# Sparse attention of a four-layer block on one core: index weights and values projected with the weights stationary, the keys' squares ahead of pooling, the pairs in another order

**Trace summary.** How to read it: one execution, slowest core, us unless ns; L and a number is a source line. 1 busy time by engine, 2 the same in 40 slices (tenths; PEclk the granted TensorE clock), 3 DMA queues, 4 the chain that set the end, 5 groups by cost and what they waited for, 6 DMA issues and landing times.

```text
span 1321.7 us, 21020 instructions
## 1 busy us (share of the span) xinstructions
PE 1233.7 (93%) x8609; PEld 1134.3 (86%) x8609; DVE 793.8 (60%) x1253; ACT 617.5 (47%) x962; POOL 120.5 (9%) x159
## 2 busy tenths in 40 slices
PE   3899999998989899999999879999999989999998
PEld 2889998876788899887789659999989977999997
DVE  7887987654586354455557546555555555655554
ACT  2557623433456354555444265344354655543442
POOL 0200000032030000012105020000000343000000
PEclk9989999998989899999999799999999999999999
DMA  9996779501647446422442324555555333455552
GB/s 330 300 304 191 255 245 297 192 1 62 192 145 237 146 149 206 127 96 96 136 128 73 117 89 145 192 191 182 180 181 160 116 108 107 149 187 180 181 187 95
DMA packets 164959, 219.93 MB, mean 166 GB/s; under 512 B 5884, under 2 KB 135840, under 8 KB 164864
## 3 DMA queue, kind: packets, MB, share of 16 engines
q1 hardware_dynamic: 163840, 216.69, 50.6%
q0 software_dynamic: 1024, 1.90, 0.5%
HBM read 217.53 MB, written 1.05 MB: 165 GB/s over the span
## 4 chain that ended last, share of the span: by engine, by line
PE 74%; DVE 12%; ACT 6%; DMA 5%; issue 2%; SPq 0%; POOL 0%; ACTq 0%; DVEq 0%
PE ps L662 11%; PE ps L663 11%; PE ps L666 11%; PE ps L725 5%; PE ps L726 5%; PE ps L730 5%; DMA raw_weights<-in_a_w_in 4%; DVE w_lo L1673 4%; PE ps L698 3%; PE ps L699 3%; PE ps L703 3%; DVE acc L1755 2%; ACT w_hi L1322 1%; PE ps L923 1%; PE ps L958 1%
## 5 line engine op out<-in xcount | busy, mean ns | idle before, releaser
L1673 DVE TENSOR_TENSOR w_lo<-raw_weights,w_hi 128x1024 fp32r<-128x1024 f32 x348 | 426.9, 1237 | 287.0 <-ACT w_hi L1322 285.7
L1322 ACT ACTIVATE w_hi<-raw_weights 128x1024 fp32r<-128x1024 f32 x348 | 362.0, 1053 | 393.9 <-PE ps L730 101.7
L662 PE MATMUL ps<-act_hi,w_hi 128*128 128x256 f32 x1616 | 405.2, 288 | 5.1 <-ACT w_hi L1322 5.0
L663 PE MATMUL ps<-act_lo,w_hi 128*128 128x256 f32 x1616 | 398.0, 284 | 0.0
L662 PEld LDWEIGHTS ps<-act_hi,w_hi 128*128 128x128 f32 x1616 | 310.9, 192 | 13.5 <-issue 10.5
L663 PEld LDWEIGHTS ps<-act_lo,w_hi 128*128 128x128 f32 x1616 | 311.2, 193 | 2.8 <-issue 2.2
L666 PE MATMUL ps<-act_hi,w_lo 128*128 128x256 f32 x1616 | 228.2, 284 | 2.8 <-DVE w_lo L1673 2.8
L666 PEld LDWEIGHTS ps<-act_hi,w_lo 128*128 128x128 f32 x1616 | 209.6, 193 | 3.6 <-DVE w_lo L1673 3.6
L725 PE MATMUL ps<-w_hi,act_hi 128*128 128x512 f32 x328 | 132.5, 404 | 10.1 <-POOL act_lo L531 4.2
L726 PE MATMUL ps<-w_hi,act_lo 128*128 128x512 f32 x328 | 130.1, 397 | 0.0
L730 PE MATMUL ps<-w_lo,act_hi 128*128 128x512 f32 x328 | 90.1, 394 | 0.1
(11 more groups left out here) (264 smaller groups left out, 1441.4 us busy)
## 6 DMA issues: line engine op xcount, KB each, us to landing
raw_weights<-in_ffn_w SPq DMA_DIRECT2D x66, 1024.0 KB, 5.1
raw_weights<-in_a_w_in SPq DMA_DIRECT2D x32, 1024.0 KB, 6.2
raw_weights<-in_mod_w SPq DMA_DIRECT2D x24, 1024.0 KB, 5.6
raw_weights<-in_kv_w SPq DMA_DIRECT2D x16, 1024.0 KB, 5.7
raw_weights<-in_b_w_in SPq DMA_DIRECT2D x16, 1024.0 KB, 5.5
raw_weights<-in_od_w_qkv SPq DMA_DIRECT2D x12, 1024.0 KB, 5.2
raw_weights<-in_kv_mod_w SPq DMA_DIRECT2D x8, 1024.0 KB, 5.4
raw_weights<-in_a_w_out SPq DMA_DIRECT2D x8, 1024.0 KB, 5.1
```

Of the source, the lines that this page charges most:

```text
L662: pe.matmul(dst, wh[:, k, :], act_hi[:, base + k, :], start=(k == 0), stop=False)
L663: pe.matmul(dst, wh[:, k, :], act_lo[:, base + k, :], start=False, stop=False)
L1322: act.activation(half_view(w_hi, s), HALVES[s][2], ACT.Copy).then_inc(hi_done, 1)
L1673: dve.tensor_tensor(half_view(w_lo, s), HALVES[s][2], half_view(w_hi, s).bitcast(F32), ALU.subtract).then_inc(lo_done, 1)
```

**Starting point.**

- median of 3 runs: 1318.49 us (1314.9 to 1359.22)
- the profiled execution's own time: 1323.47 us
- its span in the trace: 1321.7 us
- TensorE busy: 1233.7 us, 93%
- VectorE busy: 793.8 us, 60%
- ScalarE busy: 617.5 us, 47%
- GpSimd busy: 120.5 us, 9%
- transfers: 219.93 MB, mean 166 GB/s
- the sparse stage, from the first index projection to the feed-forward after it: 677.6 to 799.1 us

**Reference program.**

```
proj = h @ w_in            # q 512 | k 128 | v 128 | qi 256 | ki 64 | wi 4 | u 512
q, k = rms_norm(q per head), rms_norm(k per head)        # 8 query heads, 2 key heads of 64
rel   = relu(einsum('bthd,bsd->bths', qi, ki))           # 4 index heads
score = einsum('bths,bth->bts', rel, wi) * IDX_SCALE     # then causal
_, sel = top_k(score, 64)                                # 64 keys for each query
p = softmax(q . k[sel] * 64**-0.5);  attn = p . v[sel]
pooled = (moving means of u over 2, 4, 8, 16 tokens - u) @ pool_w * pool_scale
x = x + concatenate([attn, pooled]) @ w_out              # w_out is 1024 x 1024
```

**Change tried.** It has four parts. (1) The index weights: their four columns are repeated 32 times to fill a half of 128 columns, so `features` can take them; ScalarE copies four rows of the result to `ev_w_rows`, TensorE turns them in two transposes ahead of the index products, and ScalarE copies them to `w_idx`. (2) The values also go through `features`, then by a copy on ScalarE, two transposes and a second copy. (3) The keys' sums of squares and ScalarE's step on them stand ahead of the pooling products. (4) The pairs: chunk 7 moves from between logits 2 and values 1 to after turn 3, chunks 0 and 1 one place forward, turn 2 ahead of logits 3; on VectorE the second pooled pair's split stands ahead of the first scaling and of the second maxima, and the first two conversions of that stretch stand otherwise. The pieces of the output weights are cut anew to match (`EV_OUT`), two of them with rows that lie apart, and in `choose` the low parts fall in other rounds.

```diff
+EV_OUT = [(4, 5), (6, 0), (1, 7), (2, 3)]
-    pieces += [("ev_out", n) for n in (2, 3, 0, 1)]
+    pieces += [("ev_out", n) for n in range(4)]
...
+            if kind == "ev_out":
+                first, second = EV_OUT[piece[1]]
+                for j in (0, 1) if first < second else (1, 0):
+                    add_half(n, by_k(slot(n), 2)[:, j, :], lambda v: v)
...
-                add_half(n, w[:, :, 64:68], lambda v: by_k(v[:, 0:KD * 4]))
+                src = w[:, :, 64:68].rearrange("p k (a n) -> p k a n", a=1)
+                add_half(n, src.to_broadcast([P, KD, 32, 4]),
+                         lambda v: v.rearrange("p (k a n) -> p k a n", k=KD, a=32))
...
+            if kind == "ev_out":
+                low, high = sorted(EV_OUT[i])
+                by_chunk = a["ev_w_out_2"][0].rearrange("(k p) n -> p k n", p=P)
+                return rows, by_chunk[:, low:high + 1:high - low, :]
...
+        ev_w_rows, ev_v_rows = big[0:4, 0, 2560:2816], big[:, 0, 2816:3072]
...
             s = next_half("ev_small")
-            wh, wl = (by_k(half_flat(w, s)[:, 0:KD * 4]) for w in (w_hi, w_lo))
-            wait_lo(s)
-            for t in range(NT):
-                dst, tok = bank[:, T + 4 * t:T + 4 * t + 4], slice(t * P, (t + 1) * P)
-                for k in range(KD):
-                    pe.matmul(dst, act_hi[:, k, tok], wh[:, k, :], start=(k == 0), stop=False)
-                    pe.matmul(dst, act_lo[:, k, tok], wh[:, k, :], start=False, stop=False)
-                    ins = pe.matmul(dst, act_hi[:, k, tok], wl[:, k, :], start=False, stop=(k == KD - 1))
-            close_unit(ins, s)
+            close_unit(features(bank[:, T:2 * T], s, SELF), s)
             used(s)
...
             wait_read(pe, "ev_i", 1)
+            for t in range(NT):
+                pe.transpose(ps[:, 4, S3 + 4 * t:S3 + 4 * t + 4], ev_w_rows[:, t * P:(t + 1) * P], ident[0:4, 0:4])
...
             bank = open_unit("ev_v")
             s = next_half("ev_kv")
-            wh, wl = by_k(half_flat(w_hi, s)), by_k(half_flat(w_lo, s))
-            wait_lo(s)
+            close_unit(features(bank[:, 0:T], s, SELF), s)
+            used(s)
+            head_square_sums(ones64, 18)
+            pe.wait_ge(st("ev_v_copied"), 1)
             for t in range(NT):
-                dst, tok = bank[:, t * P:(t + 1) * P], slice(t * P, (t + 1) * P)
-                for k in range(KD):
-                    pe.matmul(dst, act_hi[:, k, tok], wh[:, k, :], start=(k == 0), stop=False)
-                    pe.matmul(dst, act_lo[:, k, tok], wh[:, k, :], start=False, stop=False)
-                    ins = pe.matmul(dst, act_hi[:, k, tok], wl[:, k, :], start=False, stop=(k == KD - 1))
-            close_unit(ins, s)
-            used(s)
+                ins = pe.transpose(bank[:, T + t * P:T + (t + 1) * P], ev_v_rows[:, t * P:(t + 1) * P], ident)
+            ins.then_inc(st("ev_v_turned"), 1)
             n = AT[("pool_w", 0)]
...
             raw_use[n] = (unit_ready, unit[0])
-            head_square_sums(ones64, 18)
...
             ds_logits(2)
-            ev_out_chunk(7)
+            ev_out_chunk(0)
             ds_pv(1)
+            ds_turn(2)
             ds_logits(3)
-            ev_out_chunk(0)
-            ds_turn(2)
             ev_out_chunk(1)
             ds_pv(2)
             ds_turn(3)
+            ev_out_chunk(7)
+            ds_pv(3)
             ev_out_chunk(2)
-            ds_pv(3)
             ev_out_chunk(3)
...
-            act.activation(w_idx, bank[:, T:T + 8], ACT.Copy, scale=float((HIDX * HD2) ** -0.5))\
+            act.activation(ev_w_rows, bank[0:4, T:2 * T], ACT.Copy, scale=float((HIDX * HD2) ** -0.5))\
                 .then_inc(unit_free["a"], 1)
             for h in range(HIDX):
                 act.wait_ge(st("ev_rel"), h + 1)
+                if h == 0:
+                    act.activation(w_idx, ps[:, 4, S3:S3 + 8], ACT.Copy)
...
             bank = unit_of("ev_v", 0)
-            act.activation(evv, bank[:, 0:T].rearrange("p (t d) -> p t d", t=2), ACT.Copy).then_inc(unit_free["a"], 1)
+            act.activation(ev_v_rows, bank[:, 0:T], ACT.Copy).then_inc(st("ev_v_copied"), 1)
+            scale_unit(18, HD2)
+            act.wait_ge(st("ev_v_turned"), 1)
+            act.activation(evv, bank[:, T:2 * T].rearrange("p (t d) -> p t d", t=2), ACT.Copy)\
+                .then_inc(unit_free["a"], 1)
...
-            scale_unit(18, HD2)
...
-            first_out = first_half[AT[("ev_out", 2)]]
+            first_out = first_half[AT[("ev_out", 0)]]
+            advance(first_out + 3)
             ds_exps(0)
-            advance(first_out + 3)
+            advance(first_out + 4)
             ds_exps(1)
-            advance(first_out + 4)
             ds_take_turned(0)
...
             ds_take_out(1)
+            ds_take_turned(2)
             advance(first_out + 7)
             ds_exps(3)
-            ds_take_turned(2)
             ds_take_out(2)
...
-            choose(Q0, P, {2: last_i + 9, 5: last_i + 10, 8: last_i + 11})
+            choose(Q0, P, {1: last_i + 10, 4: last_i + 11})
...
             ds_maxima(0)
+            split_pooled(1)
+            advance(first_out + 2)
+            ds_scales(0)
+            ds_maxima(1)
             advance(first_out + 3)
-            ds_scales(0)
-            split_pooled(1)
-            ds_maxima(1)
-            advance(first_out + 4)
             ds_scales(1)
```

More of the change, by code:

```diff
@@ L276, in build @@
                 continue
-            if kind in ("a_out", "b_out", "ev_out", "od_out", "w2"):
+            if kind == "ev_out":
+                first, second = EV_OUT[piece[1]]
+                for j in (0, 1) if first < second else (1, 0):
+                    add_half(n, by_k(slot(n), 2)[:, j, :], lambda v: v)
+            elif kind in ("a_out", "b_out", "od_out", "w2"):
                 for j in range(2):
@@ L358, in build @@
                      "fx_logits fx_max fx_exp fx_prob fx_turned fx_tcopied fx_o fx_out "
-                     "ev_rel ev_relu ev_score_used "
+                     "ev_rel ev_relu ev_score_used ev_v_copied ev_v_turned "
                      "ev_mixed ev_scaled ev_pool_hi ev_pooled "
@@ L402, in piece_dma @@
                 return wide, col_tile(a["od_w_qkv_2"][0], T * i, T)
-            if kind in ("a_out", "b_out", "ev_out", "od_out"):
-                w = {"a_out": "a_w_out", "b_out": "b_w_out", "ev_out": "ev_w_out_2", "od_out": "od_w_out_2"}[kind]
+            if kind == "ev_out":
+                low, high = sorted(EV_OUT[i])
+                by_chunk = a["ev_w_out_2"][0].rearrange("(k p) n -> p k n", p=P)
+                return rows, by_chunk[:, low:high + 1:high - low, :]
+            if kind in ("a_out", "b_out", "od_out"):
+                w = {"a_out": "a_w_out", "b_out": "b_w_out", "od_out": "od_w_out_2"}[kind]
                 return rows, row_tile(a[w][0], 2 * i, 2)
```

**Outcome.** Run time went down by 1.6%.

The changed kernel takes 1298.53 us (median of 4 runs, 1297.75 to 1298.97), the kernel before 1318.92 us: ratio 0.9837, 95% interval 0.9809 to 0.9866, by the medians 20.4 us less. The forecast was 1297. The gain is clear of the spread of the runs; at 1.6% it lies within the 2% that the prediction took for what a measurement tells from no change.

What follows compares the result with a forecast made beforehand. TensorE was taken to set three quarters of the end, with hand-overs to VectorE and ScalarE in the sparse stage. 6.8 + 9.4 + 6.0 = 22.2 us off 1318.5 gave 1296.3, stated as 1297; range 1288 to 1308.

Steps and rivals of the forecast that it cites:

- Index weights, 6.8: Index weights as 24 matmuls, next half at full clock, less small transposes and copy: VectorE's scores start 6.8 us earlier.
- Values and keys' squares, 9.4: From scores to first logits: VectorE's wait for the keys' root goes; first logits 9.4 us sooner beyond the index weights' gain.
- The new wait: After the values TensorE idles 3.4 us, as ScalarE's copy stands behind a conversion waiting for an output-weight transfer.
- inner chain: From values to logits: transfer lands 728.0, conversion to 729.1, copy 729.5, transposes 729.9, pooling and first logits 733.4.
- The half clock: Pooling products after TensorE's idle stretch run at half clock, taking 3.5 us as before.
- bound of 10.9: Values and keys' squares: with pooling at full clock, the keys' norm sets the first logits, 10.9 us in all.
- Pairs, 6.0: From first logits to feed-forward: 6.6 us of TensorE waits less 1.6 kept, plus 1.0 for clock: 6.0 us.
- 1 (packed): Whole stage: transfer lands sooner, clock stays full, no turn waits: 26 to 28 us, 1291; chance 0.17.
- 2 (ScalarE's queue): In the pairs, a late third output transfer holds exponentials 1; pairs win nothing: 16.2 us, 1302; chance 0.18.
- 3: Picks' low parts wait or the clock falls anyway, and values' copy is held longer: 8 to 15 us, about 1307; chance 0.12.
- 4: Slower: the values' copy stands behind a very late transfer; at 40 us landing the kernel is at 1331; chance 0.03.
- The sum: Whole sparse stage: index weights, values with keys' squares, and pairs together give 22.2 us.

Runs made afterwards that it cites:

- e1: The kernel before with only the index weights projected through `features` (24 matmuls of 256 columns): 1314.89 us, ratio 0.997.
- e6: The changed kernel with its index weights as 48 matmuls of 128 columns, tokens moved in two blocks, same stationary side: 1301.46 us.
- e5: The changed kernel with the values' copy on ScalarE moved ahead of the conversion that waits for output weights: 1297.69 us, ratio 0.9821.
- a2: The changed kernel without any edit, timed and profiled a third time beside other runs: 1301.52 us, ratio 0.9864.
- e4: The kernel before with only the pairs' order, the output weights' cut and the conversions between pairs changed: 1314.52 us, ratio 0.9946.
- e7: The changed kernel with the keys' sums of squares and ScalarE's root put back behind the pooling products: 1301.2 us.
- e23: The kernel before with only values through `features`, keys' squares ahead of pooling and new rounds of low parts: 1313.24 us, ratio 0.9953.
- e10: The changed kernel with the pairs' first steps on VectorE and ScalarE as before, TensorE's new order kept: 1307.56 us, ratio 0.9888.

**Why the prediction was right.**

Step by step, each against the first profiles of the kernel before and the changed one.

- *Index weights, 6.8*: 6.92. The mechanism stands (e1, e6): half as many matmuls, 2.5 us, and a clock that doesn't fall, 4.4. How much the clock's part is depends on the execution: 5.3 in all against two other profiles. The forecast took it whole from one, and that this one was met to 0.1 is luck.
- *Values and keys' squares, 9.4*: 9.42. The new wait was there, 3.52 us (3.4 forecast), behind the copy that stands behind a transfer, and e5 showed that cause by taking it away. Its inner chain came out as well: with the 2.67 us of the earlier start added, the waiting conversion began at 728.1 (728.0 forecast) and the first logits at 733.3 (733.4). The half clock that it wrote in behind the idle stretch was there; in a2 it wasn't, and there this share is 11.0, the prediction's bound of 10.9 at full clock, with the norm leading as it said.
- *Pairs, 6.0*: 5.40. The waits came out as 0.57 and 0.92 (0.5 and 1.1; the prediction's working gives 1.1 for both, so the 0.5 had no working behind it). The second exponentials start 7.0 us after the first logits, 10.4 before: 3.4 sooner, 3 forecast. ScalarE's last copy ended 30.2 us after the first logits, 36.9 before; 6.7 less. Of this 1.3 was lost behind it, since the norm's matmuls ran at low clock, 5.44 for 4.15 us. That term had no line in the sum: I had written that the feed-forward gets what ScalarE's copies get. In a2, e4, e5 and e7 the norm took 4.12 to 4.15 us, so it is the execution's and not the change's alone.
- *Rivals*: 1 (packed) holds in one of its three conditions in a2, whose stage is 24.2 us shorter: the clock stayed full, but ScalarE waited for the transfer as long (3.98 us), and the waits ahead of the turns stayed. 2 (ScalarE's queue) did not happen, by 0.6 us. 3 and 4 did not.
- *The sum*: 22.2 forecast, 21.74 in the stage, 20.4 in time on the first comparison and 17.6 to 19.3 on the next three. The 21.74 rests on one profile of each kernel: beside the same profile of before, the others of the changed kernel give 21.2, 21.5 and 24.2, and with the index weights of e4 and e23 the stage before would be 1.6 us shorter, an estimate from those two. So the hit to half a microsecond is luck, the size of about 20 is not. The totals move by several us in code that is the same: the stage's first matmul is at 671.8 to 686.6 us in the profiles other than those of e23 and e10, while behind the stage every profile takes 521.4 to 522.6 us. This movement ahead of the stage, and why the single parts show 4.5, 6.1 and 4.9 us by medians for 7.2, 8.9 and 5.2 of stage (the last two from the first score on), stays open.

**What to carry to other kernels.**

When a stage's lead changes from engine to engine, cost a change at each hand-over: three shares, measured alone, added up here to the whole, each within the 1 to 2 us that the place of the clock's fall makes. Before a new copy is put into a queue, read what that queue does just ahead of it; here it was a conversion behind a transfer, 3.5 us of idle TensorE. What such idle time costs is read at the next hand-over: here nothing while the clock stayed full, 1.7 us where it fell. Count matmuls before columns where these are few.

**What the runs showed of the hardware.**

- Matmuls of 4 columns and of 128 columns start at the same distance, 0.111 us, at full clock, and 0.213 at half. The 48 of e6 (128 columns, 5.3 us) and the 48 of the earlier trace rows show the first two, and the values of e1, 128 columns at half clock for 8.80 us, the last:

```profile
724.20:733.00 8.80, 8.80 (x43) 8.80 (x43) 4.40 (x8) 1.06 (x1) 0.00 (x0) 0.50 0.38 121
```

The Trainium skill, page "TensorE: Matmul & The Clock Gate", section "LDWEIGHTS (loading the stationary operand)", prices a weight load by its columns alone; for 128 of them, as an estimate, 128/1.2 = 107 ns. With this the 0.111 us agree, as the price of one load per matmul (the row above counts 43 of each); the 0.213 us at the lower clock don't, as the page's formula has no clock in it.
- The clock's fall isn't fixed by the code. After the same idle stretch of 3.5 us it was at half in three profiles of one kernel and full in the fourth. It fell under the four-column matmuls in the kernel before and in e4, 2.2 and 4 us behind their start. Under the 48 matmuls of 128 columns it stayed full in e6, and was at half for nearly all of those of the values in e1, which follow a wait of 1.8 us. What decides between them isn't settled by these runs.
